# Turning the input in groups of three, three and two row tiles, with the first weight block loaded earlier

### What does this kernel compute?

```python
def rmsnorm(x, w):
    x32 = x.astype(jnp.float32)
    y = x32 * lax.rsqrt(jnp.mean(jnp.square(x32), axis=-1, keepdims=True) + EPS)
    return y.astype(x.dtype) * w
...
    proj = h @ w_in          # h = rmsnorm(meta tokens and x), (1040, 1024) @ (1024, 3280)
...
    return h[:, N_META:]
```

### What was edited?

Turned pieces now leave in groups of three, three and two row tiles (384, 384 and 256 columns) in place of two groups of four, 24 turns and evictions in place of 16. The first weight block and the meta rows are loaded right behind the first row tile. ScalarE's squares, VectorE's small steps and the turns on TensorE are put in a new order among them.

```diff
-    ORDER = [0, 1, NT, 2, 3, 4, 5, 6, 7]
+    ORDER = [0, NT, 1, 2, 3, 4, 5, 6, 7]
...
-    TURNS_AT = ((3,), (4,), (5, 6), (7, 8), (9, 10), (11, 12), (13, 14), (15,))
+    GROUPS_OF = ((0, 3), (3, 3), (6, 2))
+    TURNS = len(GROUPS_OF) * KD
+    TURNS_AT = ((3,), (4, 5), (6, 7, 8), (9, 10, 11), (12, 13, 14), (15, 16, 17), (18, 19, 20), (21, 22, 23))
...
         load_x(0)
-        load_x(1)
+        load_w(0)
         load_x(NT)
         sp.dma_start(k.par[:, :], io["c_par"]).then_inc(sem("id_in"), 16)
+        load_x(1)
         load_x(2)
-        load_w(0)
         load_x(3)
         load_w(1)
...
         def high(n):
-            half, kk = n // KD, n % KD
+            (t0, nt), kk = GROUPS_OF[n // KD], n % KD
             act.wait_ge(sem("turned"), n + 1)
-            c0 = META + 512 * half
-            act.activation(hT[0][:, kk, c0:c0 + 512], ps[:, BANK[n % 3], :], ACT.Copy, scale=col(k, "pre", kk)).then_inc(sem("t_hi"), 1)
+            c0, w = META + P * t0, P * nt
+            act.activation(hT[0][:, kk, c0:c0 + w], ps[:, BANK[n % 3], 0:w], ACT.Copy, scale=col(k, "pre", kk)).then_inc(sem("t_hi"), 1)
...
         square(0)
-        square(1)
         square(NT)
...
+        square(1)
+        for n in range(4):
+            high(n)
         square(2)
-        for n in range(3):
+        for n in (4, 5):
             high(n)
         square(3)
-        high(3)
+        for n in (6, 7):
+            high(n)
         square(4)
-        high(4)
+        for n in (8, 9):
+            high(n)
         square(5)
-        high(5)
-        high(6)
+        for n in (10, 11):
+            high(n)
         square(6)
-        high(7)
-        high(8)
+        for n in (12, 13):
+            high(n)
         square(7)
-        high(9)
-        high(10)
+        for n in (14, 15):
+            high(n)
...
-        for n in range(11, 2 * KD):
+        for n in range(16, TURNS):
             high(n)
...
         rsqrt_before(dve, k, v[:, 0:NT + 1], ss_of, 1.0 / D, "v", 1)
-        low(9)
-        low(10)
+        for n in range(12, 16):
+            low(n)
         stats()
-        for n in range(11, 13):
+        for n in range(16, 19):
             low(n)
         diagonals()
-        for n in range(13, 2 * KD):
+        for n in range(19, TURNS):
             low(n)
...
         def turn(n):
-            half, kk = n // KD, n % KD
-            for i in range(4):
-                pe.wait_ge(sem(f"x_in{4 * half + i}"), 16)
+            (t0, nt), kk = GROUPS_OF[n // KD], n % KD
+            for i in range(nt):
+                pe.wait_ge(sem(f"x_in{t0 + i}"), 16)
             if n >= 3:
                 pe.wait_ge(sem("t_lo"), n - 2)
...
-                pe.wait_ge(sem("t_lo"), KD + kk + 1)
+                pe.wait_ge(sem("t_lo"), KD * q + kk + 1)
...
-        pe.wait_ge(sem("t_lo"), 2 * KD - 2)
+        pe.wait_ge(sem("t_lo"), TURNS - 1)
         for kk in range(KD):
             part(0, 1, kk, 1)
-        pe.wait_ge(sem("t_lo"), 2 * KD)
+        pe.wait_ge(sem("t_lo"), TURNS)
```

More of the change, by code:

```diff
@@ L397, in low @@
         def low(n):
-            half, kk = n // KD, n % KD
+            (t0, nt), kk = GROUPS_OF[n // KD], n % KD
             dve.wait_ge(sem("t_hi"), n + 1)
-            c0 = META + 512 * half
-            dve.scalar_tensor_tensor(hT[1][:, kk, c0:c0 + 512], ps[:, BANK[n % 3], :], col(k, "pre", kk), hT[0][:, kk, c0:c0 + 512].bitcast(F32),
+            c0, w = META + P * t0, P * nt
+            dve.scalar_tensor_tensor(hT[1][:, kk, c0:c0 + w], ps[:, BANK[n % 3], 0:w], col(k, "pre", kk), hT[0][:, kk, c0:c0 + w].bitcast(F32),
                                      ALU.mult, ALU.subtract).then_inc(sem("t_lo"), 1)
@@ L412, in on_vector @@
         dve.tensor_tensor(hT[1][:, :, 0:META], mtmp[:, :, :], hT[0][:, :, 0:META].bitcast(F32), ALU.subtract).then_inc(sem("mt_lo"), 1)
-        for n in range(7):
+        for n in range(10):
             low(n)
@@ L417, in on_vector @@
         dve.tensor_copy(k.mask_b[:, :], cst[:, 1, :]).then_inc(sem("consts"), 1)
-        low(7)
+        low(10)
         dve.tensor_copy(k.tri[:, :], cst[:, 0, :]).then_inc(sem("consts"), 1)
-        low(8)
+        low(11)
         dve.tensor_scalar(k.ones[:, :], cst[:, 0, :], 0.0, 1.0, ALU.mult, ALU.add).then_inc(sem("consts"), 1)
@@ L438, in turn @@
         def turn(n):
-            half, kk = n // KD, n % KD
-            for i in range(4):
-                pe.wait_ge(sem(f"x_in{4 * half + i}"), 16)
+            (t0, nt), kk = GROUPS_OF[n // KD], n % KD
+            for i in range(nt):
+                pe.wait_ge(sem(f"x_in{t0 + i}"), 16)
             if n >= 3:
                 pe.wait_ge(sem("t_lo"), n - 2)
-            for i in range(4):
-                mm = pe.transpose(ps[:, BANK[n % 3], P * i:P * i + P], xt[:, 4 * half + i, P * kk:P * kk + P], k.ident[:, :])
+            for i in range(nt):
+                mm = pe.transpose(ps[:, BANK[n % 3], P * i:P * i + P], xt[:, t0 + i, P * kk:P * kk + P], k.ident[:, :])
             mm.then_inc(sem("turned"), 1)
```

### What does the profiler show before the change?

One profiled execution on the slowest core, in us unless ns is written; L12 is line 12 of the kernel. 1 busy time (PEld: TensorE's weight loads), 2 busy tenths in 40 slices (PEclk: granted clock), 3 DMA queues, 4 the chain that ended last, 5 costly groups with the idle time before them and its releaser, 6 DMA issues.

```text
span 1547.6 us, 22730 instructions
## 1 busy us (share of the span) xinstructions
PE 1517.4 (98%) x7919; PEld 1307.4 (84%) x7919; DVE 1051.6 (68%) x1729; ACT 716.0 (46%) x1445; POOL 781.3 (50%) x686
## 2 busy tenths in 40 slices
PE   9999999999999999899999999999999999999997
PEld 8999998878888889788887888788888888888885
DVE  5856516256878778777778789765565677747676
ACT  5232211245656555566664554444444445444542
POOL 7534444134767766953321425776666135405653
PEclk9999999999999999999999999999999999999999
DMA  6444622226556545798878642454444696535666
GB/s 219 113 138 127 181 55 62 68 63 191 167 166 173 163 131 171 236 338 310 313 283 298 238 165 94 149 177 150 150 150 150 218 380 229 192 110 192 195 197 150
DMA packets 225796, 280.64 MB, mean 181 GB/s; under 512 B 21400, under 2 KB 148224, under 8 KB 225696
## 3 DMA queue, kind: packets, MB, share of 16 engines
q1 hardware_dynamic: 224688, 275.69, 54.8%
q0 software_dynamic: 1008, 3.67, 1.3%
HBM read 180.63 MB, written 98.66 MB: 180 GB/s over the span
## 4 chain that ended last, share of the span: by engine, by line
PE 81%; DVE 10%; issue 2%; ACT 2%; DMA 2%; POOL 2%; SPq 0%; DVEq 0%; ACTq 0%; POOLq 0%
PE ps L2981 19%; PE ps L2972 16%; PE ps L825 7%; PE ps L884 6%; PE ps L2842 5%; PE ps L1801 3%; PE ps L2918 3%; PE ps L840 2%; PE ps L856 2%; PE ps L1717 2%; PE ps L1739 2%; PE ps L458 1%; DVE pTlo L2020 1%; PE ps L1769 1%; PE ps L1786 1%
## 5 line engine op out<-in xcount | busy, mean ns | idle before, releaser
L2981 PE MATMUL ps<-dw_hi,df_hi 128*128 128x512 f32 x448 | 174.5, 389 | 1.6 <-DVE dw_lo L3568 1.6
L2981 PE MATMUL ps<-dw_lo,df_hi 128*128 128x512 f32 x448 | 174.3, 389 | 0.0
L2981 PE MATMUL ps<-dw_hi,df_lo 128*128 128x512 f32 x448 | 174.3, 389 | 0.0
L178 POOL TENSOR_TENSOR ring<-stage,zero 128x512 fp32r<-128x512 f32 (+2 forms) x75 | 83.7, 1116 | 150.8 <-DMA stage<-w_in 47.9
L3563 DVE TENSOR_TENSOR df_lo<-df_raw,df_hi 128x512 fp32r<-128x512 f32 x112 | 114.2, 1020 | 49.6 <-ACT df_hi L3259 48.5
L3568 DVE TENSOR_TENSOR dw_lo<-dw_raw,dw_hi 128x512 fp32r<-128x512 f32 x96 | 80.6, 840 | 43.8 <-ACT dw_hi L3268 26.4
L3259 ACT ACTIVATE df_hi<-df_raw 128x512 fp32r<-128x512 f32 x112 | 70.3, 627 | 71.8 <-DMA df_raw<-d_f 71.6
L180 POOL TENSOR_TENSOR ring<-stage,ring 128x512 fp32r<-128x512 f32 (+2 forms) x75 | 100.5, 1340 | 5.9
L2981 PEld LDWEIGHTS ps<-dw_hi,df_hi 128*128 128x128 f32 x448 | 84.1, 188 | 19.5 <-DVE df_lo L3563 2.0
L2981 PEld LDWEIGHTS ps<-dw_lo,df_hi 128*128 128x128 f32 x448 | 84.1, 188 | 17.5
L2981 PEld LDWEIGHTS ps<-dw_hi,df_lo 128*128 128x128 f32 x448 | 84.1, 188 | 17.4
(11 more groups left out here) (543 smaller groups left out, 4536.8 us busy)
## 6 DMA issues: line engine op xcount, KB each, us to landing
df_raw<-d_f SPq DMA_DIRECT2D x112, 256.0 KB, 2.7
d_f<-fa SPq DMA_DIRECT2D x105, 256.0 KB, 2.1
dw_raw<-w_mlp_down SPq DMA_DIRECT2D x96, 256.0 KB, 3.0
landA<-w_mlp_up SPq DMA_DIRECT2D x52, 256.0 KB, 3.2
stage<-w_in SPq DMA_DIRECT2D x40, 256.0 KB, 2.7
stage<-w_out SPq DMA_DIRECT2D x28, 256.0 KB, 5.3
xt<-x SPq DMA_DIRECT2D x8, 512.0 KB, 6.9
d_xT<-xdT SPq DMA_DIRECT2D x8, 512.0 KB, 3.3
```

What stands on the lines that cost most here:

```text
L178: pool.tensor_tensor(hi, src, k.zero[:, 0:1].broadcast_to([P, width]), ALU.add).then_inc(k.sem(fam + "_hi"), 1)
L2981: mm = pe.matmul(ps[:, base + t, :], F_AT[q % SLOTS][a][:, P * t:P * t + P], W_AT[q % SLOTS][b][:, :], start=(fresh and (a, b) == (0, 0)), ...
```

### How long did it take before?

| | |
|---|---|
| time, median of 3 runs | 1550.25 us (1548.08 to 1550.91) |
| the profiled execution | 1549.37 us, span 1547.6 us |
| granted TensorE clock | 0.996 |
| TensorE matmul busy | 1517.4 us (98%) |
| VectorE busy | 1051.6 us (68%) |
| ScalarE busy | 716.0 us (46%) |
| GpSimd busy | 781.3 us (50%) |
| the turns of the norm stage (L445) | from 10.52 us, the last at 33.46 us |

### What did the forecast say?

Input bounds the norm stage until TensorE begins at 12.80 us, then TensorE. Waits of 4.7 us less 1.5 gained lose 3.2 us, of which later stages may absorb 0.4: 1553.0 us, range 1549.2 to 1555.4.

### Faster or slower?

The kernel needs nearly the same time, 0.21% more.

| | before | after |
|---|---|---|
| time, median | 1550.26 us | 1553.88 us (1552.52 to 1555.92) |
| ratio to before | | 1.0021, 95% interval 1.0011 to 1.0031 |
| the profiled execution | 1549.37 us, span 1547.6 us | 1554.28 us, span 1552.5 us |
| granted TensorE clock | 0.996 | 0.995 |
| TensorE matmul busy | 1517.4 us | 1519.8 us |

The kernel is 0.21% slower; the ratio compares the fast runs of both kernels (one execution of before took 8612.69 us), and the quotient of the two medians is 1.0023. In the traces the loss lies in one stretch: the first matmul comes 0.6 us sooner, the second column range starts 4.7 us later, and from the projection on the two executions run alike.

What follows compares the result with a forecast made beforehand.

Steps and rivals of the forecast that it cites:

- 3.2 us lost in the norm stage: Norm stage: TensorE waits of 4.7 us less 1.5 us gained at the start.
- The likeliest outcome of the forecast: Whole kernel: time within 0.2% of before, chance 0.53; slower had 0.40 and faster 0.07.
- about 1 us each: VectorE and ScalarE: 24 evictions in place of 16 cost roughly 1 us more in sum on each engine.
- The forecast's other side: Norm stage: if ScalarE and VectorE keep pace, the 1.5 us at the start stay, 1548.8 us; faster had chance 0.07.
- The start: Start of the norm stage: with nine transposes for twelve and narrower evictions, first matmul about 1.5 us earlier.
- the third row tile would be in by about 9.2 us: Input loads: third tile in by about 9.2 us, as the first weight block behind it reached GpSimd at 9.23.
- 0.5 us at turn 14: Norm stage, turn 14: TensorE waits 0.5 us.
- 1.5 us at turns 15 to 17: Norm stage: TensorE waits 1.5 us over these turns; VectorE holds turns 12 to 15 until the last square is done.
- 1.2 + 0.9 us: End of norm stage: diagonals ahead of the release turn 22 needs, 1.2 us; second column range waiting for turn 22, 0.9 us.
- At turn 11: Norm stage, turn 11: TensorE waits about 0.6 us.
- All waits together: Norm stage: TensorE's waits at turns 11, 14, 15 to 17, 22 and the second column range sum to 4.7 us.
- 0.4 us be made up: Later stages: they may absorb 0.4 us of the 3.2 us lost.

### Why was the prediction right?

The forecast was 1553.0 us, from 3.2 us lost in the norm stage; it came to 1553.88. The direction and the mechanism held, some of its terms did not. In the two traces the projection starts 4.6 us later, while the medians differ by 3.6 us, so a part of the closeness is luck. The likeliest outcome of the forecast, a time within 0.2%, was just missed: the ratio is 1.0021, and its interval, 1.0011 to 1.0031, lies on both sides of that border.

**The main cause** is what stands between the evictions in VectorE's program, and second in ScalarE's, now that up to three turns in one burst share three banks. From the first matmul to the second column range TensorE took 21.0 us before and 26.3 us after, 5.3 us more. With all small steps taken from between the same 24 evictions it took 22.6 us. So about 3.5 us are those steps; 0.2 us is a second weight block that came late; 0.3 us are three more transposes behind the first matmul (0.11 us each in the chain); and the last 1.3 us are mainly the second column range's wait for an eviction of a turn only just issued. The steps are VectorE's above all: with only its constants, statistics and diagonals moved away the stretch was 24.0 us, with only the squares left out 26.1. What the squares cost, about 1.1 us, shows only once VectorE's steps are gone. Before the change the same steps stood between 16 evictions, two turns in a burst, and TensorE did not wait for them; how much of the difference is the burst of three and how much the new places of the steps, no run separates.

**The engines' time for more evictions cost nothing between the bursts.** They take 1.4 us more on VectorE and 1.9 us more on ScalarE (about 1 us each was forecast), but with nothing between them every burst ran without a wait; both engines had idle time for it. The regrouping still could not win: even so the stretch was 22.6 us, 1.6 us longer than before, and the start gained 0.6. The forecast's other side, 1548.8 us if ScalarE and VectorE kept pace, counted neither the three transposes that move behind the first matmul nor the wait at the second column range.

**The start gained 0.6 us, not 1.5.** The step that failed is that the third row tile would be in by about 9.2 us, read from the landing of a weight block in one execution, and that the first turn would then come some 1.2 us earlier. In the kernel after, the tile let the first turn start at 10.27 us. TensorE was not free at 9.2 us either: eight matmuls on zeros stand ahead of the first turn in its program. They ended at 9.93 us, and in the kernel before at 10.07 (TensorE's lines of before):

```profile
7.96 2.11 PE L464 MATMUL ps<-hTlo 128*128 128x512 f32 x8
10.52 1.50 PE L445 MATMUL ps<-ident,xt 128*128 128x128 f32 x12 [0.45 <-DMA xt<-x]
```

So before the change only 0.45 us of TensorE's wait was for the tile, and an earlier tile alone could not bring the first turn 1.2 us forward. In six profiled executions with the new load order the first turn started at 9.62 to 11.59 us, in three of them (9.62, 9.90, 9.91) right behind those eight matmuls and without a wait for a tile, and the first matmul came at 11.55 to 13.52, 12.2 in the mean; before it was 12.80 in the one profile there is. Landing times of one execution are not good to half a microsecond.

**The wait at the fifth block was put in the wrong place.** The forecast had 0.5 us at turn 14, for short constants, and 1.5 us at turns 15 to 17, for the last square. Measured: 2.0 us at turns 13 and 14 (the fifth block took 4.88 us where 2.9 is its work), and 0.6 us at 15 to 17. The casts of the identity and the mask took 1.18 and 1.08 us, not 0.31 and 0.21 as before. That hides the wait behind it, and the two together are 2.5 us against 2.0 forecast. When GpSimd was held back the casts took 0.22 us each, and the forecast's wait at turns 15 to 17 appeared: 1.6 us. With the constants moved behind the evictions it was 1.3 us. Each half alone gave little: 0.3 us of the stretch with the casts short, 0.9 with the constants moved, 0.2 with the squares left out; with the constants moved the kernel took 1553.86 us, the same as with the change.

**The end was read about right.** 1.2 + 0.9 us were forecast for the diagonals ahead of turn 22's bank and for the second range's wait for turn 22; the eighth block with its turns took 4.35 us where 2.6 is its work, 1.8 us of waiting. At turn 11, where 0.6 us was forecast, it was 0.4. All waits together came to about 4.7 us, as forecast, but from terms that erred both ways: that the sum is right is partly luck. Outside the sum stood the three transposes (0.3 us) and the late second weight block (0.2 us).

**In the two traces nothing was absorbed later.** The forecast let 0.4 us be made up; from the first matmul of the projection to the end it was 1504.4 and 1504.7 us. The load order was no visible part of the loss: with the groups of the change and the loads of before the kernel took 1553.95 us.

### What carries over to other kernels?

When a ring of buffers is drained by engines that run their programs in order, list what stands between two drains on each engine; here bursts of three turns on a ring of three banks exposed it, 3.5 us in all. Two such waits at the same place hide one another: judge a fix by the stretch with both away, not by the gain of one. A finer split of evictions can be free in engine time and still cost, if the steps between them stay where they were.

### What did the runs show of the hardware?

A small cast on VectorE from SBUF to SBUF was held while GpSimd computed: 1.18 and 1.08 us beside its weight cuts, each ending 0.1 us behind the end of an instruction of GpSimd, and 0.22 us each with GpSimd waiting. How long depended on where in GpSimd's instruction the cast began. GpSimd was as busy in the kernel before, yet there the first cast began only 0.23 us ahead of the end of such an instruction and the second 0.07 us ahead of the next one, and they took 0.31 and 0.21 us. That price did not carry over to another place in the program. VectorE and GpSimd before:

```profile
22.18 0.31 DVE L416 CAST ident_b<-ident 128x128 bf16<-128x128 f32 x1
22.42 0.21 DVE L417 CAST mask_b<-cst 128x128 bf16<-128x128 f32 x1
```

```profile
21.37 1.04 POOL L178 TENSOR_TENSOR ring<-stage,zero 128x512 fp32r<-128x512 f32 x1
22.49 1.28 POOL L180 TENSOR_TENSOR ring<-stage,ring 128x512 fp32r<-128x512 f32 x1
```

The low parts, which read PSUM and SBUF, took 0.60 us beside the cuts and 0.61 in the mean of all 16 of that width: not held. It goes the other way too: a weight cut took 2.27 us when the diagonals on VectorE began 0.56 us ahead of it, against 1.29 us. Timeline of VectorE and of GpSimd after:

```profile
34.82 1.69 DVE L400 TENSOR_TENSOR diag<-ident,stat 128x1152 f32<-128x1152 f32 x1
```

```profile
33.02 1.28 POOL L180 TENSOR_TENSOR ring<-stage,ring 128x512 fp32r<-128x512 f32 x1
34.26 1.03 POOL L178 TENSOR_TENSOR ring<-stage,zero 128x512 fp32r<-128x512 f32 x1
35.38 2.27 POOL L180 TENSOR_TENSOR ring<-stage,ring 128x512 fp32r<-128x512 f32 x1
```

The Trainium skill, "SBUF — State Buffer", section "Who interferes with whom", states that copies and casts in a two-port mode of VectorE contend with GpSimd for a shared port pair, that its instructions with two SBUF inputs contend with a GpSimd instruction that reads SBUF, and that the one that issues first holds the pair for its whole instruction while the other is blocked. The casts at 1.18 and 0.22 us and the cut at 2.27 us agree with it; whether the casts ran in a two-port mode, no run here shows.
